# Last two up tiles of a PEER block: their 256 rows dealt to the DMA engines by load, in four partly filled gathers

## The edit

Tiles 0 to 29 are gathered and applied as before. The rows of tiles 30 and 31 go to four places (30 to 33), each a gather of at most 128 rows. How many rows of them each of the 16 DMA engines gets is computed from the number of rows that it has fetched in tiles 0 to 29: `count_loads` sums the kept rows, one matmul (`sum_loads`) adds them up by engine, `deal` turns the sums into a row number for each partition of each place (0 where it stays empty), and two groups of matmuls with the resulting one-hot matrices move the row indices (`move_index`) and the spread weights (`move_weights`) to their new partitions. An engine's rows fill the places from the last one backwards. A position without a row has an out-of-bounds index and the weight zero. GpSimd waits for the moved indices before it issues place 30; place 33 is the one in quarters. TensorE applies 33 places by full matmuls, and then the quarters. The scaffold of tile placement and of semaphore names is left out here.

```diff
@@ -80,6 +80,7 @@
 USES = ([("same", n) for n in range(ROW_END[MERGE_ROW])] + [("merge", 0)]
         + [("same", n) for n in range(ROW_END[MERGE_ROW], len(SAME))] + [("merge", 1)])
 UP_AFTER_ROW = {18 + i: i for i in range(9)}
+INDEX_AFTER, WEIGHTS_AFTER = 13, 18
 QUARTERED = 1
 
 
@@ -109,7 +110,14 @@
 B_SUM = 5
 
 
-GATHERS = [(0, i) for i in range(TILES)] + [(1, i) for i in range(TILES)]
+LOOSE = 2
+FIXED = TILES - LOOSE
+PLACES = 2 * LOOSE
+UPS = FIXED + PLACES
+DEALT = 8 * LOOSE
+MAGIC = 12582912.0
+DEALS = 13
+GATHERS = [(0, i) for i in range(TILES)] + [(1, i) for i in range(UPS)]
 
 
 def down_load(i):
...
@@ -382,16 +419,18 @@
             pool.wait_ge(index_up_step, 5 * b + 5)
 
         for n, (is_up, i) in enumerate(GATHERS):
-            load, quartered = CHUNKS + n, i - (TILES - QUARTERED)
+            load, quartered = CHUNKS + n, i - (UPS - QUARTERED)
             if not is_up and i % TOPK == 0:
                 pool.wait_ge(index_ready, i // TOPK + 1)
             if is_up and i == 0:
                 nc.gpsimd.tensor_copy(index_f[:], index[:]).then_inc(index_f_ready, 1)
-            if is_up and i % BATCH == 0:
+            if is_up and i < TILES and i % BATCH == 0:
                 aim(i // BATCH)
+            if is_up and i == FIXED:
+                pool.wait_ge(index_at_ready, 1)
             if is_up and quartered >= 0:
                 for b in range(4):
-                    nc.gpsimd.tensor_scalar(index_4[:, quartered, b:b + 1], index_up[:, i:i + 1], 4.0, float(b),
+                    nc.gpsimd.tensor_scalar(index_4[:, quartered, b:b + 1], index_at[:, PLACES - 1:PLACES], 4.0, float(b),
                                             ALU.mult, ALU.add).then_inc(index_4_ready, 1)
             wait_freed(pool, load - RING)
             rows = ring[load % RING]
@@ -404,8 +443,9 @@
                         bass.IndirectOffsetOnAxis(ap=index_4[:, quartered, b:b + 1], axis=0),
                         bounds_check=bound_4, oob_is_err=False).then_inc(s_quarter[quartered][b], 16)
             elif is_up:
+                chosen_rows = index_up[:, i:i + 1] if i < FIXED else index_at[:, i - FIXED:i - FIXED + 1]
                 nc.gpsimd.indirect_dma_start(
-                    rows[:, :], None, up_d, bass.IndirectOffsetOnAxis(ap=index_up[:, i:i + 1], axis=0),
+                    rows[:, :], None, up_d, bass.IndirectOffsetOnAxis(ap=chosen_rows, axis=0),
                     bounds_check=bound, oob_is_err=False).then_inc(s_rows[load % RING], 16)
             else:
                 nc.gpsimd.indirect_dma_start(
@@ -819,16 +859,46 @@
                            ident[rows, rows], start=True, stop=True)
             m.then_inc(extra_merged, 1)
 
+        def sum_loads():
+
+            pe.wait_ge(loads_ready, 1)
+            matmul(ps[:, B_EXTRA[0], 0:3 * P], kept_rep[:], sums_of[:].rearrange("p a n -> p (a n)"), start=True,
+                   stop=True).then_inc(loads_summed, 1)
+
+        def move_index():
+
+            pe.wait_ge(deal_step, DEALS)
+            for a in range(PLACES):
+                for b in range(LOOSE):
+                    m = matmul(ps[:, B_EXTRA[0], 3 * P + a:3 * P + a + 1], taken[:, b, a, :], loose_at[:, b:b + 1],
+                               start=(b == 0), stop=(b == LOOSE - 1))
+            m.then_inc(index_moved, 1)
+
+        def move_weights():
+
+            pe.wait_ge(merged, 2)
+            for a in range(PLACES):
+                for b in range(LOOSE):
+                    m = matmul(ps[:, B_EXTRA[1], a * OWN:(a + 1) * OWN], taken[:, b, a, :], spread[:, FIXED + b, :],
+                               start=(b == 0), stop=(b == LOOSE - 1))
+            m.then_inc(weights_moved, 1)
+
+        def weights_of(i):
+            return spread[:, i, :] if i < FIXED else spread_at[:, i - FIXED, :]
+
         def apply(i):
 
-            pe.wait_ge(merged, i // HALF + 1)
+            if i < FIXED:
+                pe.wait_ge(merged, i // HALF + 1)
+            else:
+                pe.wait_ge(spread_at_ready, 1)
             wait_loaded(pe, up_load(i))
             rows = ring[up_load(i) % RING][:, :].rearrange("p (j b c) -> p b j c", j=PIECES, b=4)
             for b in range(4):
-                matmul(ps[b * OWN:(b + 1) * OWN, B_UP[0], 0:HEAD], spread[:, i, :], rows[:, b, 0:PIECES - 1, :],
+                matmul(ps[b * OWN:(b + 1) * OWN, B_UP[0], 0:HEAD], weights_of(i), rows[:, b, 0:PIECES - 1, :],
                        start=False, stop=False)
             for b in range(4):
-                m = matmul(ps[b * OWN:(b + 1) * OWN, B_UP[1], 0:PIECE], spread[:, i, :], rows[:, b, PIECES - 1, :],
+                m = matmul(ps[b * OWN:(b + 1) * OWN, B_UP[1], 0:PIECE], weights_of(i), rows[:, b, PIECES - 1, :],
                            start=False, stop=False)
             m.then_inc(up_used, 1)
 
@@ -848,15 +918,19 @@
                     collected += 1
             if ROW_END[i] == n + 1 and i in UP_AFTER_ROW:
                 apply(UP_AFTER_ROW[i])
-        for i in range(len(UP_AFTER_ROW), TILES - 1):
+        sum_loads()
+        for i in range(len(UP_AFTER_ROW), UPS - 1):
             apply(i)
-        pe.wait_ge(merged, 2)
-        rows = ring[up_load(TILES - 1) % RING][:, :].rearrange("p (j b c) -> p b j c", j=PIECES, b=4)
+            if i == INDEX_AFTER:
+                move_index()
+            if i == WEIGHTS_AFTER:
+                move_weights()
+        rows = ring[up_load(UPS - 1) % RING][:, :].rearrange("p (j b c) -> p b j c", j=PIECES, b=4)
         for j in range(PIECES):
             pe.wait_ge(s_quarter[0][j], 16)
             bank, cols = (B_UP[0], slice(j * PIECE, (j + 1) * PIECE)) if j < PIECES - 1 else (B_UP[1], slice(0, PIECE))
             for b in range(4):
-                m = matmul(ps[b * OWN:(b + 1) * OWN, bank, cols], spread[:, TILES - 1, :], rows[:, b, j, :],
+                m = matmul(ps[b * OWN:(b + 1) * OWN, bank, cols], weights_of(UPS - 1), rows[:, b, j, :],
                            start=False, stop=(j >= PIECES - 2))
             m.then_inc(piece_done, 1)
 
@@ -1092,6 +1166,95 @@
             v_.tensor_tensor(spread[:, tiles, :], spread[:, tiles, :], bcast(keep[:, tiles], OWN),
                              ALU.mult).then_inc(merged, 1)
 
+        def plan():
+
+            dve.wait_ge(fg_kept, 1)
+            n_u, high, low = (engine_u[:, a, :] for a in range(3))
+            v_.tensor_copy(n_u[:, 0:P], iota[:]).then_inc(plan_step, 1)
+            v_.tensor_copy(n_u[:, P:P + 1], part_id).then_inc(plan_step, 1)
+            dve.wait_ge(plan_step, 2)
+            v_.tensor_scalar(high, n_u, 6, 3, ALU.logical_shift_right, ALU.logical_shift_left).then_inc(plan_step, 1)
+            v_.tensor_scalar(low, n_u, 2, 7, ALU.logical_shift_right, ALU.bitwise_and).then_inc(plan_step, 1)
+            dve.wait_ge(plan_step, 4)
+            v_.tensor_tensor(engine_f[:], high, low, ALU.add).then_inc(plan_step, 1)
+            dve.wait_ge(plan_step, 5)
+            v_.tensor_scalar(high, n_u, 5, 1, ALU.logical_shift_right, ALU.bitwise_and).then_inc(plan_step, 1)
+            dve.wait_ge(plan_step, 6)
+            v_.tensor_scalar(high, high, 2, None, ALU.logical_shift_left).then_inc(plan_step, 1)
+            v_.tensor_scalar(low, n_u, 3, None, ALU.bitwise_and).then_inc(plan_step, 1)
+            dve.wait_ge(plan_step, 8)
+            v_.tensor_tensor(count_of[:], high, low, ALU.add).then_inc(plan_step, 1)
+            dve.wait_ge(plan_step, 9)
+            for a in range(PLACES):
+                v_.tensor_scalar(placed_by[:, a, :], count_of[:, 0:P], 1.0, float(8 * (a - PLACES)), ALU.mult,
+                                 ALU.add).then_inc(plan_step, 1)
+            mine, theirs = engine_f[:, P:P + 1], engine_f[:, 0:P]
+            v_.tensor_scalar(sums_of[:, 0, :], theirs, mine, -16.0, ALU.is_equal, ALU.mult).then_inc(plan_step, 1)
+            v_.tensor_scalar(sums_of[:, 1, :], theirs, mine, -16.0, ALU.is_gt, ALU.mult).then_inc(plan_step, 1)
+            v_.tensor_scalar(dealt[:, 0, :], theirs, float(DEALT), None, ALU.mult).then_inc(plan_step, 1)
+            v_.tensor_scalar(dealt[:, 1, :], theirs, float(DEALT), float(DEALT), ALU.mult, ALU.add).then_inc(plan_step, 1)
+            dve.wait_ge(plan_step, 17)
+            v_.tensor_scalar(sums_of[:, 0, :], sums_of[:, 0, :], 1.0, None, ALU.add).then_inc(plan_step, 1)
+            v_.tensor_tensor(sums_of[:, 1, :], sums_of[:, 1, :], theirs, ALU.add).then_inc(plan_step, 1)
+            dve.wait_ge(plan_step, 19)
+            v_.tensor_tensor(sums_of[:, 2, :], sums_of[:, 0, :], sums_of[:, 1, :], ALU.add).then_inc(plan_step, 1)
+
+        kept_rows, most, least = loads[:, 0:1], loads[:, 1:2], loads[:, 2:3]
+        widest, part = loads[:, 3:4], loads[:, 4:5]
+
+        def count_loads():
+
+            dve.wait_ge(keep_step, 4)
+            v_.tensor_reduce(kept_rows, keep[:, 0:FIXED], AX.X, ALU.add).then_inc(plan_step, 1)
+            dve.wait_ge(index_f_ready, 1)
```

(81 more changed lines are left out.)

## The program it belongs to

```python
def peer_ffn(xn, wq, keys, down, up):
    q = (xn @ wq).reshape(B, T, PEER_HEADS, 2, PEER_HALF)
    s = jnp.einsum("bthpd,hpnd->bthpn", q, keys)
    ...                                    # two top-16 selections
    expert_idx = jnp.take_along_axis(cand_idx, pos, axis=-1)   # 8 heads x 16 experts a token
    gate = jax.nn.softmax(top_score, axis=-1)
    u = jnp.take(down, ib, axis=0)         # rows of 2048 floats, 8 KB
    hidden = jnp.einsum("rd,rhkd->rhk", xb, u)
    act = gb * jax.nn.gelu(hidden, approximate=False)
    v = jnp.take(up, ib, axis=0)           # the rows that the change deals out
    return jnp.einsum("rhk,rhkd->rd", act, v)
...
h = h + peer_ffn(rms_norm(h, ffn_norm_g[l]), ...)
h = rms_norm(h, final_norm_g)
```

## Baseline

| | before |
|---|---|
| median of 3 runs | 400.02 us |
| profiled execution, its time | 399.4 us |
| its span, slowest core (3) | 397.8 us |
| spans of the 8 cores | 393.9 to 397.8 us |
| TensorE, busy share of the span | 72% |
| DMA, mean rate over the span | 326 GB/s |
| gathers (software queue), share of 16 engines | 46.8% |

### One profiled run, no edit

One profiled execution on the slowest core, in us unless ns is written; L12 is line 12 of the kernel. 1 busy time (PEld: TensorE's weight loads), 2 busy tenths in 40 slices (PEclk: granted clock), 3 DMA queues, 4 the chain that ended last, 5 costly groups with the idle time before them and its releaser, 6 DMA issues.

```text
span 397.8 us, 5707 instructions; the slowest of 8 cores (393.9 to 397.8 us)
## 1 busy us (share of the span) xinstructions
PE 287.9 (72%) x1950; PEld 108.8 (27%) x1950; DVE 136.9 (34%) x223; ACT 118.9 (30%) x241; POOL 124.2 (31%) x141
## 2 busy tenths in 40 slices
PE   0399784788677777486446357998899899988355
PEld 0133222236223111041014121122222434355123
DVE  0500634500100021208043779999994300020001
ACT  0211201101500122011010165699989446420001
POOL 0000000024000000000782228889887753525400
PEclk9999999999856596756555555599999959999956
DMA  7999999999999999999999999999999999999971
GB/s 203 317 349 341 341 341 343 340 344 323 339 350 337 334 348 347 336 349 320 341 348 340 332 343 340 340 337 325 343 344 329 340 338 334 334 338 332 333 279 40
DMA packets 18927, 129.61 MB, mean 326 GB/s; under 512 B 2599, under 2 KB 2983, under 8 KB 3367
## 3 DMA queue, kind: packets, MB, share of 16 engines
q1 hardware_dynamic: 9074, 65.22, 48.4%
q0 software_dynamic: 9392, 63.26, 46.8%
q10 hardware_dynamic: 434, 0.76, 0.7%
HBM read 132.83 MB, written 0.26 MB: 335 GB/s over the span
## 4 chain that ended last, share of the span: by engine, by line
SPq 32%; PE 27%; DMA 25%; issue 6%; DVE 5%; ACT 4%; POOL 1%; ACTq 0%; DVEq 0%; POOLq 0%
SPq L311 31%; DMA ring<-in_weights 18%; PE ps L807 10%; DMA ring<-in_up,index_up 6%; PE ps L789 6%; PE ps L828 3%; ACT same L543 3%; DVE ring L1059 2%; PE ps L831 1%; PE ps L818 1%; PE ps L792 1%; PE ps L584 1%; PE ps L658 1%; PE ps L768 1%; SPq L317 1%
## 5 line engine op out<-in xcount | busy, mean ns | idle before, releaser
L411 POOL DMA_INDIRECT ring<-in_down,index x32 | 49.0, 1532 | 121.8 <-PE ps L584 92.9
L543 ACT ACTIVATE same<-ps,small 128x1024 f32<-128x1024 f32 (+7 forms) x80 | 76.6, 962 | 32.9 <-PE ps L789 22.2
L1059 DVE SCALAR_TENSOR_TENSOR ring<-ring,xrep 128x2048 f32<-128x2048 f32 x32 | 71.5, 2285 | 15.5 <-DMA ring<-in_down,index 15.3
L584 PE MATMUL ps<-ring,hg 128*64 128x512 f32 x192 | 47.7, 625 | 30.5 <-DVE fold_rep L881 16.4
L807 PE MATMUL ps<-same,spread 128*32 128x512 f32 (+3 forms) x288 | 58.1, 666 | 3.4 <-DVE spread L1068 3.3
L407 POOL DMA_INDIRECT ring<-in_up,index_up x31 | 38.4, 1239 | 24.4 <-PE ps L831 14.0
L828 PE MATMUL ps<-ring,spread 128*32 128x384 f32 x248 | 36.3, 559 | 11.7 <-DMA ring<-in_up,index_up 11.0
L584 PE MATMUL ps<-ring,xg 128*32 128x512 f32 x128 | 27.5, 941 | 23.4 <-DMA ring<-in_weights 23.4
L789 PE MATMUL ps<-code 32*128 32x512 bf16 (+3 forms) x144 | 35.8, 419 | 8.5 <-ACT same L543 6.7
L584 PE MATMUL ps<-ring,mix 128*32 128x512 f32 x128 | 22.7, 796 | 9.4 <-DMA ring<-in_weights 9.4
L584 PEld LDWEIGHTS ps<-ring,hg 128*64 128x64 f32 x192 | 13.7, 141 | 57.7 <-issue 57.5
(11 more groups left out here) (171 smaller groups left out, 271.2 us busy)
## 6 DMA issues: line engine op xcount, KB each, us to landing
ring<-in_weights SPq DMA_DIRECT2D x60, 1024.0 KB, 33.4
pool_w<-in_pool_w SPq DMA_DIRECT2D x1, 1024.0 KB, 36.3
keys<-in_keys SPq DMA_DIRECT2D x1, 1024.0 KB, 33.4
hT<-in_hT ACTq DMA_DIRECT2D x1, 512.0 KB, 8.8
ring<-in_down,index POOLq DMA_INDIRECT x32, 35.3
ring<-in_up,index_up POOLq DMA_INDIRECT x31, 23.5
out<-out_sb SPq DMA_DIRECT2D x1, 192.0 KB, 2.1
vec<-in_vec ACTq DMA_DIRECT2D x1, 160.0 KB, 12.4
```

The lines of the kernel that those rows point to most:

```text
L411: nc.gpsimd.indirect_dma_start(rows[:, :], None, down_d, bass.IndirectOffsetOnAxis(ap=index[:, i:i + 1], axis=0)).then_inc(s_rows[load % R ...
L543: nc.scalar.activation(same[n % len(same)][:, lo - h * SPLIT:hi - h * SPLIT], seen.rearrange("p a c -> p (a c)")[:, lo - h * SPLIT:hi - h ...
L584: m = matmul(ps[part:part + width, bank, :], stationary[:, k0 + k, :], ring[c % RING][:, k * COLS:(k + 1) * COLS], start=(r == 0 and k * w ...
L1059: v_.scalar_tensor_tensor(out=rows, in0=rows, scalar=1.0, in1=xrep[:], op0=ALU.mult, op1=ALU.mult, accum_out=hidden[:, i:i + 1]).then_inc( ...
```

## Timing with the edit

The edit hardly moved the run time (+0.42%).

The changed kernel takes 401.8 us, the median of 7 runs (399.71 to 402.08), against 400.02 us for the kernel before (399.33 to 400.45, 7 runs). The ratio is 1.0042, 95% interval 1.0026 to 1.0058: slower by 1.8 us between the medians.

A forecast was written before the change was run, and what follows sets the result against it. The prediction took uneven gathers to bound the kernel's end, then TensorE after the change: from 387.04 us, 3.5 us at half clock, 1.65 us and half the quarters gave 393.1 against 393.01; with other cores' small gain, 399.8 us, range 397.8 to 402.0.

The forecast's parts named there:

- The late DMA engine's last transfers leave the path: End of the gathers: dealing takes nearly all rows of places 30 to 33 from the late engine; no separate size given.
- Tile 29 stays, and the end becomes TensorE's: End of span: undealt tile 29 still lands at 387.04 us; places 30 to 32 and quarters follow, two more full applies.
- VectorE's chain of small steps and the later issues cost nothing: Ahead of the dealt gathers' issue: the 24.05 us between issue and landing leave room for the chain, taken off the path.
- TensorE's clock rises 3.5 us after tile 29 starts: TensorE's tail: 2.1 applies at 0.50, 1.9 taking 1.65 us, quarters half of 1.87; end 393.1 us against 393.01.
- The other side: TensorE's tail: clock at 0.50 to the end, ending at 395.63 us, 2.6 us later, or 402.6 us; slower had chance 0.34.
- the two cases: TensorE's tail: clock rising after 3.5 us, change about zero; or clock at 0.50 to the end, 2.6 us later.
- Other cores may gain: Cores with another clock in the last microseconds may gain a little, so the time was put 0.2 us below before.
- the sum: TensorE's tail counted from tile 29 at 387.04 us: four applies and the quarters, ending at 393.1 us.
- the expected gain: Whole kernel: 399.8 us, 0.2 below before, from other cores gaining a little; faster had chance 0.36.

## Review

### Why the prediction was wrong

The prediction put the time at 399.8 us, 0.2 us below before, in a range of 397.8 to 402.0 us; the time was 401.8 us, ratio 1.0042 [1.0026, 1.0058], 1.8 us above before. It holds the range and has the wrong side.

The main cause of the loss is that TensorE applies two more full tiles behind tile 29, the last tile that the dealing does not move. Without the matmuls of those two places, with all the rest of the change kept, the ratio to the kernel before was 0.9992 [0.9967, 1.0017]; with two such applies alone added to the kernel before it was 1.0037 [1.0012, 1.0062]; the whole change had 1.0042, and 1.0053 [1.0023, 1.0084] when it was measured again.

- *The late DMA engine's last transfers leave the path, with all dealt rows landed when tile 29 lands or soon after.* Right only in part. On core 6 in the second measurement the first three of the four dealt gathers landed at 391.85 to 392.34 us and tile 29 started at 391.82, but the last quarter of the fourth landed at about 396.5 us. Over eight cores the last quarter landed 3.3 and 4.2 us after the start of tile 29 (two executions), against 4.9 us in the kernel before. On the slowest cores TensorE waited for none of it, as it was still busy with the applies ahead; why the relief was not larger, and whether the late engine had only more rows or was also slower for each, stays open.
- *Tile 29 stays, and the end becomes TensorE's, with four applies and the quarters behind its landing.* Right. They ran unbroken for 7.1 to 7.3 us on the slowest cores of two executions, where 6.0 and 6.4 us were spent on the two slowest cores of the kernel before, waits included.
- *VectorE's chain of small steps and the later issues cost nothing.* Borne out within the interval: with all of them kept and only the two applies' matmuls left out, the ratio was 0.9992 [0.9967, 1.0017].
- *TensorE's clock rises 3.5 us after tile 29 starts, so that 2.1 applies go at 0.50 and 1.9 at 1.00, and the tail comes out as long as before.* This is the step that failed. The clock rose about 5.3 us after tile 29 on core 0 of the changed kernel's profile (granted 0.50 up to 390 us, 0.66 over the two microseconds from there, tile 29 at 386.05). By the two prices that the forecast used, 1.68 us an apply at 0.50 and 0.87 at 1.00, that makes 5.3 / 1.68 = 3.15 applies slow and 0.85 fast, and 5.3 + 0.85 x 0.87 + 0.95 = 7.0 us for the tail (7.12 was measured) where the forecast had 6.1: about 1 us later than before, not level with it. On the five cores that were at 0.50 when tile 29 started, the rise came 3.6, 5.3, 5.3, 5.5 and 5.7 us after it, worked out in the same way. The level matters more than the work: with extra matmuls put into TensorE's waits the clock was at 1.00 and the same tail took 4.57 us on core 6; at mostly 0.50 it took 7.25.
- *The other side: the clock stays at 0.50 to the end, 2.6 us slower.* The measured 1.8 us lies between the two cases.
- *Other cores may gain.* The single profile could not carry this, and the time is that of the slowest core. In the changed kernel's profile some cores had a granted clock of 1.00 throughout their tail (core 2 took from 386.2 to 390.7 us, 4.5 us), but the slowest two had 0.50 for most of it.

The trace of the kernel before had already shown that 3.5 us is too short. On its core 3 some 3.4 us of matmuls without a break went ahead of the rise, counted from the start of tile 30 at 389.46 us, while the sum starts at tile 29, 387.04 us; by the granted 0.80 in the two microseconds from 392 the rise came at about 392.8 us, 5.8 us after tile 29 had started. On core 6, just as slow (397.8 us), matmuls ran unbroken from 389.08 to 392.73 us and the clock did not rise (its stretches, busy time of the five engines, granted clock, DMA share, GB/s):

```profile
390.00:392.00 2.00, 2.00 (x36) 1.67 (x32) 0.00 (x0) 0.00 (x0) 0.00 (x0) 0.50 0.07 23
392.00:394.00 2.00, 1.58 (x20) 1.16 (x12) 0.75 (x2) 0.84 (x4) 0.00 (x0) 0.50 0.00 0
```

The 1 us worked out for one core is less than the 1.8 us measured. That profile was of the shortest of seven executions; where the rest comes from is not shown in a trace and stays open.

The Trainium skill's page "TensorE: Matmul & The Clock Gate", section "HAM oscillation — how this bites in real kernels", tells of a matmul kernel whose waits for DMA send TensorE back to the half clock. The trace agrees, though the waits are shorter than the 3 to 5 us told there: on core 0 of the changed kernel TensorE waited 1.80 and 1.84 us for two tiles in a row, and the granted clock was 1.00 before the first and 0.50 after the second.

Where did the expected gain go? With every engine given the same 16 rows, and so without relief for the late engine, the ratio was 1.0048 [1.0028, 1.0069], no different from the changed kernel's: TensorE, with the two added applies to do, did not wait for the late rows on core 6 either way. And without the two applies the kernel with dealing was level with the one before; that interval leaves room for a gain of 0.3% at most.

### What to carry to other kernels

Before balancing the end of a stream of transfers, count what the consumer has to do after the last transfer that is not balanced, at the clock that it has while it waits. Splitting the balanced work into more pieces adds whole pieces of consumer work at that very place; here two applies, 1.7 us each at the half clock, cost more than the relief of one late DMA engine gave. Count the delay until the clock rises from the point where the sum starts, and look at every slow core for it: here it was 3.6 to 5.7 us where 3.5 had been put. A later stage that works in order hides a gain behind its oldest unfinished piece.

### What the hardware showed beside that

A gather with no rows is not a fast gather. With every engine given 16 rows, the first two of the four dealt gathers (places 30 and 31) have no row at all, and they took 24.2 us or more from issue to landing on core 6, where the median of the 30 gathers ahead was 26.6 us. Place 30 with its few rows, applied ahead of tiles 28 and 29, kept TensorE waiting for 4.73 us, until 392.07 us, about when tile 29 had started in the usual order (391.82 us, in another execution); with that order the kernel had 1.0090 [1.0065, 1.0114]. It looks as if such a gather lands no earlier than the slowest engine is through its share of the gathers ahead; the landing times agree with that, and no run showed the engines one by one. The Trainium skill's page "DMA: Bandwidth & Descriptors", section "Why a DMA increments its semaphore by 16 and not by 1", says that for software-generated transfers all 16 engines count up the semaphore, whatever the transfer's shape; the trace agrees with that, as the first gather without a row, issued at 364.81 us, landed between 389.0 and 390.5 us, and tile 29 started at 390.50.
